# Order of the score matmuls in grouped-query attention: part by part instead of pass by pass

**Trace summary.** The page is one execution under the profiler, slowest core; times in us unless marked ns, Lnnn a source line. Parts: engine busy times, 40 slices in busy tenths (PEclk is TensorE's granted clock), DMA queues, the critical chain, the costliest instruction groups (busy, mean ns, idle before and its releaser), DMA issues. The chain is left out here.

```text
span 2713.9 us, 47159 instructions
## 1 busy us (share of the span) xinstructions
PE 2386.3 (88%) x19349; PEld 2177.9 (80%) x19349; DVE 1444.5 (53%) x2038; ACT 1069.2 (39%) x1753; POOL 335.3 (12%) x347
## 2 busy tenths in 40 slices
PE   5996687888899999989967788895999999999993
PEld 4985465778899999989845667794999999999992
DVE  5577556774422222245665667743555555555556
ACT  4332136673422112143321366633444444444443
POOL 0055333001000000000553330012000000000002
PEclk8998899999899999989988999997999999999996
DMA  5332764703122322222127200025676676567664
GB/s 209 94 85 45 203 209 160 248 1 94 47 78 59 90 78 63 59 57 87 56 53 205 90 6 1 1 63 194 181 231 204 181 230 207 173 196 238 196 183 163
DMA packets 453116, 340.49 MB, mean 125 GB/s; under 512 B 90961, under 2 KB 421151, under 8 KB 451935
## 3 DMA queue, kind: packets, MB, share of 16 engines
q1 hardware_dynamic: 436383, 277.43, 35.2%
q10 hardware_dynamic: 11520, 41.95, 4.8%
q0 software_dynamic: 5056, 18.88, 1.8%
HBM read 287.68 MB, written 50.53 MB: 125 GB/s over the span
## 5 line engine op out<-in xcount | busy, mean ns | idle before, releaser
L2360 PE MATMUL ps<-h_hi,w_hi 128*128 128x256 f32 x1408 | 399.5, 284 | 1.6 <-DVE h_lo L2506 1.6
L2360 PE MATMUL ps<-h_hi,w_lo 128*128 128x256 f32 x1408 | 399.0, 283 | 0.0
L2360 PE MATMUL ps<-h_lo,w_hi 128*128 128x256 f32 x1408 | 399.0, 283 | 0.0
L2514 DVE TENSOR_TENSOR w_lo<-w_raw,w_hi 128x2048 fp32r<-128x2048 f32 (+1 forms) x180 | 309.1, 1756 | 119.0 <-ACT w_hi L2409 119.0
L2360 PEld LDWEIGHTS ps<-h_hi,w_hi 128*128 128x128 f32 x1408 | 270.6, 192 | 4.7 <-issue 2.0
L2360 PEld LDWEIGHTS ps<-h_lo,w_hi 128*128 128x128 f32 x1408 | 270.7, 192 | 2.8
L2360 PEld LDWEIGHTS ps<-h_hi,w_lo 128*128 128x128 f32 x1408 | 270.6, 192 | 0.0
L2409 ACT CAST w_hi<-w_raw 128x2048 fp32r<-128x2048 f32 (+1 forms) x180 | 256.4, 1474 | 0.1
L2747 PE MATMUL ps<-ffn_h_hi,w_hi_ffn 128*128 128x320 f32 x704 | 161.9, 311 | 5.5 <-DVE ffn_h_lo L378 4.2
L2421 ACT ACTIVATE tokens_then_blocks<-ps 128x256 f32<-128x256 f32 x88 | 33.8, 384 | 325.8 <-PE ps L2360 325.7
L2747 PE MATMUL ps<-ffn_h_lo,w_hi_ffn 128*128 128x320 f32 x704 | 161.3, 311 | 0.0
(11 more groups left out here) (447 smaller groups left out, 5478.0 us busy)
## 6 DMA issues: line engine op xcount, KB each, us to landing
w_raw<-in_moe_w_gu SPq DMA_DIRECT2D x182, 512.0 KB, 5.1
w_raw<-in_moe_w_down SPq DMA_DIRECT2D x91, 512.0 KB, 5.9
G_decay<-in_ada_w ACTq DMA_DIRECT2D x54, 512.0 KB, 4.7
w_ahead<-in_ffn_w_gu SPq DMA_DIRECT2D x44, 512.0 KB, 5.3
slots_h<-tm SPq DMA_DIRECT2D x13, 1024.0 KB, 11.2
slots_y<-tm SPq DMA_DIRECT2D x12, 1024.0 KB, 11.3
w_ahead<-in_ffn_w_down SPq DMA_DIRECT2D x16, 704.0 KB, 4.7
oA<-in_ada_w ACTq DMA_DIRECT2D x20, 512.0 KB, 5.5
```

The costliest lines, as they stand in the source:

```text
L2360: mm = pe.matmul(ps[:, j % 2, half * BLK:(half + 1) * BLK], gu(wt, j, half, k), x[:, k, :], start=(k == 0 and n == 0), stop=(k == KC - 1 a ...
L2514: dve.tensor_tensor(wlo[:, q, part], raw[:, q, part], whi[:, q, part].bitcast(F32), ALU.subtract).then_inc(s["lo_d" if down else "lo_u"], 1)
```

**Timings so far.**

- time, median of 3 runs: 2712.31 us (2711.96 to 2715.64)
- the profiled execution: 2715.64 us, of it 2713.9 us in the span of the profile
- PE (TensorE matmul) busy: 2386.3 us, 88%
- PEld (TensorE weight load) busy: 2177.9 us, 80%
- DVE (VectorE) busy: 1444.5 us, 53%
- ACT (ScalarE) busy: 1069.2 us, 39%
- first matmul of a B part (L1712): 108 matmuls, median 280 ns
- second matmul of a B part (L1714): 108 matmuls, median 324 ns
- 458 to 520 us, B units of layer 0: PE 57.27 us busy, DVE 42.25, ACT 38.77, granted clock 1.00
- 1575 to 1662 us, B units of layer 1: PE 77.36 us busy, DVE 55.92, ACT 54.55, granted clock 0.98

**Computes.**

```python
def gqa_attend(q, k, v):
    B, T = q.shape[:2]
    qg = q.reshape(B, T, KV_B, H_B // KV_B, HEAD_DIM)

    def blk(qi):
        s = jnp.einsum('bqkgd,bskd->bkgqs', qi, k).astype(jnp.float32) * (HEAD_DIM ** -0.5)
        p = jax.nn.softmax(s, axis=-1).astype(v.dtype)
        return jnp.einsum('bkgqs,bskd->bqkgd', p, v)

    return sweep_query_blocks(blk, qg).reshape(B, T, B_W)
```

**Change tried.** In a score tile of a B unit, the matmuls were issued pass by pass: the 128-row matmul of the 512-key part, that of the 256-key part, then the 64-row matmul of each part. Now they are issued part by part: both matmuls of the 512-key part, then both of the 256-key part. The C units and the one-part context tile issue the same instructions in the same order as before.

```diff
                         qs = slice(t * P, (t + 1) * P)
-                        parts = [(ps[:, 2 * (n % 2) + (a - k0) // 512, 0:min(512, k1 - a)], slice(a, min(a + 512, k1)))
-                                 for a in range(k0, k1, 512)]
-                        if kind == "B":
-                            g = h // 3
-                            r = slice(g * HD, g * HD + HD)
-                            for out, ks in parts:
-                                pe.matmul(out, qB[:, h, qs], kB[:, g, ks], start=True, stop=False)
-                            for out, ks in parts:
-                                mm = pe.matmul(out, qB[r, h, qs], kBlo[r, ks], start=False, stop=True)
-                        else:
-                            c = 2 * h + m
-                            for out, ks in parts:
-                                mm = pe.matmul(out, qC[0:RC, c, qs], kC[0:RC, c, ks], start=True, stop=True)
+                        for a in range(k0, k1, 512):
+                            b = min(a + 512, k1)
+                            out = ps[:, 2 * (n % 2) + (a - k0) // 512, 0:b - a]
+                            if kind == "B":
+                                g = h // 3
+                                r = slice(g * HD, g * HD + HD)
+                                pe.matmul(out, qB[:, h, qs], kB[:, g, a:b], start=True, stop=False)
+                                mm = pe.matmul(out, qB[r, h, qs], kBlo[r, a:b], start=False, stop=True)
+                            else:
+                                c = 2 * h + m
+                                mm = pe.matmul(out, qC[0:RC, c, qs], kC[0:RC, c, a:b], start=True, stop=True)
                         mm.then_inc(s["scores"], 1)
```

**Estimate beforehand.** The prediction took TensorE, nearly always at work in the grouped-query scores, as the bound. 48 x 0.27 = 13.0 us more, less about 1 us for the first units, left 12 us and 2724.5 us, range 2718 to 2729 us.

**After the run.** Slower: a run takes 0.64% more time than it did.

| | before | after |
|---|---|---|
| time, median of 7 runs | 2715.64 us (2710.09 to 2724.96) | 2735.58 us (2730.99 to 2738.31) |
| ratio, after to before | | 1.0064, 95% interval 1.0046 to 1.0083 |
| the profiled execution | 2715.64 us | 2742.78 us |
| PE busy | 2386.3 us | 2413.4 us |
| DVE busy | 1444.5 us | 1447.2 us |

The kernel is slower by 0.64%, which is 17.4 us of 2715.64 (12.5 to 22.5 by the interval); the two medians themselves lie 19.9 us apart. The forecast of +12 us had the direction and the cause, and 2735.58 us lies above its range.

A forecast was written before the change was run, and what follows sets the result against it.

The forecast's parts named there:

- 48 tiles: Score tiles with two key parts: 6 units x 4 query blocks x 2 layers, each getting one more pair of shape changes.
- the price of one pair of changes: In a 768-key grouped-query score tile, one pair of 128-row/64-row shape changes was claimed to cost TensorE 0.27 us.
- Nearly all of it reaches the end: Of 13.0 us more on TensorE, nearly all lengthens the kernel, as late scores delay minimum, exponential, transposes and splits.
- about 1 us had been taken off for both: First unit of each layer has no predecessor to hold up: about 1 us off 13.0, leaving 12 us.
- The way to no change: TensorE's waits for VectorE, 5.0 us in one layer, swallow 10 of 13 us: 2715.3 us; chance within 0.2% 0.09.

**Why the prediction had the cause right and the size wrong.**

The forecast was +12 us (2724.5 us, range 2718 to 2729) from 48 tiles at 0.27 us for one more pair of shape changes each. The kernel was slower by 0.64%, 17.4 us, with medians of 2735.58 against 2715.64 us. Of the 11.1 us between forecast and measurement 3.3 us are the starting point: the forecast stood on 2712.31 us, the median of three runs of the kernel before.

**The main cause.** The new order alternates stationary operands of 128 and of 64 rows: four changes of shape per 768-key tile instead of two. At each, the next weight load doesn't run under the matmul before it (the weight load sits idle for up to 0.25 us, ended by nothing that the profile shows, and then starts together with its own matmul). The tile went from 0.99 to 1.37 us, and with the same order, banks and columns but a second operand of 128 rows it took 0.71 us, with one of 96 rows 0.72 us. So it is the 64-row shape, neither the order by itself nor two matmuls in a row into one PSUM bank. The Trainium skill, "TensorEngine Tiling (Array Packing)", section Tiling Modes, says that changing the tiling mode drains the engine, and lists row tiles of 128, 64 and 32 rows. The trace agrees for the step between 128 and 64 rows: the next weight load sits idle for up to 0.25 us. An operand of 96 rows behaved as one of 128: no idle load. The Trainium skill, "TensorE: Matmul & The Clock Gate", section Step-by-step: what each phase is for, says that weight loads are pulled ahead of matmuls in flight where their row groups don't conflict or they go to the background buffer. Between operands of 96 and 128 rows the loads did start 0.23 us ahead of their own matmuls.

**The step that failed: the price of one pair of changes.** The prediction took it as 0.99 - 2 x 0.36 = 0.27 us: a tile of the kernel before, from its first matmul to the start of the next work, less two tiles of the differential group, which have no change of shape. The pair that the new order adds cost 0.39 us. The yardstick was right (two times 0.36 is 0.72, and the tile without a change took 0.71). But the interval ended at the start of the work behind the tile, and the second change is not paid by then: that work's own weight load is exposed, so its first matmul holds up the next one. The timeline of TensorE shows it on a tile with value products behind it. Before:

```profile
484.28 0.59 PE L1712 MATMUL ps<-kB,qB 128*128 128x512 f32 x2
484.80 0.62 PE L1714 MATMUL ps<-kB_lo,qB 64*128 64x512 f32 x2
485.35 0.39 PE L1756 MATMUL ps<-p_hi,vB 128*128 128x256 f32 x1
485.57 0.28 PE L1756 MATMUL ps<-p_lo,vB 128*128 128x256 f32 x1
```

With a second operand of 128 rows:

```profile
480.60 0.47 PE L1712 MATMUL ps<-kB,qB 128*128 128x512 f32 x1
...
481.38 0.28 PE L1754 MATMUL ps<-p_hi,vB 128*128 128x256 f32 x1
481.50 0.28 PE L1754 MATMUL ps<-p_lo,vB 128*128 128x256 f32 x1
```

To the first value product it is 1.07 against 0.78 us, 0.29 us apart; from there to the second 0.22 against 0.12 us, another 0.10. Together 0.39 us. After the change the additional pair stands wholly inside the tile, and the same kind of tile shows all of it:

```profile
478.73 0.48 PE L1712 MATMUL ps<-kB,qB 128*128 128x512 f32 x1
479.14 0.50 PE L1713 MATMUL ps<-kB_lo,qB 64*128 64x512 f32 x1
479.56 0.38 PE L1712 MATMUL ps<-kB,qB 128*128 128x256 f32 x1
479.88 0.38 PE L1713 MATMUL ps<-kB_lo,qB 64*128 64x256 f32 x1
480.19 0.39 PE L1754 MATMUL ps<-p_hi,vB 128*128 128x256 f32 x1
```

480.19 - 478.73 = 1.46 us, 0.39 more than 1.07.

The tile from which the price was read has four 128-column transposes behind it, as three of the four tiles of a unit have, and there this explains only half. To the value product behind the transposes, before and then with a second operand of 128 rows:

```profile
481.96 0.51 PE L1712 MATMUL ps<-kB,qB 128*128 128x512 f32 x2
...
483.36 0.36 PE L1756 MATMUL ps<-p_hi,vB 128*128 128x256 f32 x1
```

```profile
484.22 0.40 PE L1712 MATMUL ps<-kB,qB 128*128 128x512 f32 x1
...
485.29 0.36 PE L1754 MATMUL ps<-p_hi,vB 128*128 128x256 f32 x1
```

That is 1.40 against 1.07 us: a pair whose second change stands ahead of transposes cost 0.33 us, of which 0.06 falls behind the start of the next work. The added pair has its second change ahead of a 256-column score matmul, and it cost 0.39 us here too (484.72 - 482.94 = 1.78 us after the change; 0.39 by the medians of the 30 such tiles). Why a change ahead of the transposes is cheaper is not shown. So the prediction took the price of one place in the order for that of another, and did not see all of it.

48 x 0.39 = 18.7 us where the prediction had 13.0. With this term its own sum would have been 2712.31 + 18.7 - 1 = 2730.0 us, above its range. Of the 5.6 us from there to 2735.58 the starting point is 3.3; the other 2.3 us were not traced to a step.

**Nearly all of it reaches the end: right.** The period of a unit grew from 13.10 to 14.67 us, four times 0.39. The first unit of a layer hides some of it, as was forecast, but more: in layer 1 it grew by 0.40 us only, and that layer's stretch by 8.24 us, not by 24 x 0.39 = 9.4. So 1.1 us were hidden in that layer, where about 1 us had been taken off for both. Twice 8.24 is 16.5 us, inside the measured interval of 12.5 to 22.5 us.

**The way to no change: did not happen.** By that way TensorE's waits for VectorE's splits were to swallow 10 us. Over the whole trace they were 23.2 + 23.0 = 46.2 us before and 23.6 + 23.2 = 46.8 us after. The wait is no slack: VectorE reaches the split after the minimum of a score tile, and that minimum waits for the score. One such minimum and the TensorE work that waits for the split behind it, before:

```profile
485.46 0.96 DVE L1844 TENSOR_REDUCE tm<-ps 128x1 f32<-128x768 f32 x1 [0.50 <-PE ps L1714]
...
487.16 0.63 PE L1738 MATMUL ps<-cst,tm 128*128 128x128 f32 x4 [0.76 <-DVE p_lo L1849]
```

After:

```profile
494.96 0.96 DVE L1842 TENSOR_REDUCE tm<-ps 128x1 f32<-128x768 f32 x1 [0.89 <-PE ps L1713]
...
496.66 0.63 PE L1736 MATMUL ps<-cst,tm 128*128 128x128 f32 x4 [0.76 <-DVE p_lo L1847]
```

TensorE goes on 1.70 us after the start of the minimum in both kernels, after the same wait of 0.76 us, and the minimum starts 0.39 us later after the tile's first matmul (1.57 instead of 1.18 us). Two readings support it. With the order of the two matmuls turned round in the second part (64 rows, then 128, so again two changes per tile), TensorE was busy for 12.19 us of a unit against 12.04 before, but the scores were ready 0.2 us later per tile, and the unit took 13.60 instead of 13.10 us. And with a second operand of 128 rows, so no change of shape at all, TensorE was busy for 10.37 us of a unit, 1.67 us less than before, and the period fell only by 1.06, because the waits for the splits rose from 1.06 to 1.67 us. How much of the 17.4 us is TensorE's own work and how much the later scores was not separated further: in the changed kernel both grew by the same 0.39 us per tile.

**What to carry to other kernels.**

Group matmuls by the height of their stationary operand: going from 128 rows to 64 and back cost 0.33 to 0.39 us per pair here, about three times the 0.12 us from a 256-column matmul to the next one in an undisturbed row. When such a price is read from a timeline, the interval has to run on until the pace is back to normal, past the start of the next instruction, since an exposed weight load is paid in part behind it, and the price holds for the place where it was read: what stood behind the second change made 0.06 us of difference. And a wait is not slack that a delay can use up when the engine it waits for is itself held up by the delayed result.

**What the runs showed that was not expected.**

A 96-row stationary operand between 128-row ones cost next to nothing (0.72 us per tile, against 0.71 with 128 rows), so 32 more rows are cheaper than a 64-row shape: with a second operand of 96 rows the kernel took 2702.26 us and the kernel before 2711.52 us, ratio 0.9966 (0.9948 to 0.9983). That run shows the price of the shape alone: 96 rows instead of 64 change which products enter the scores. Rows of zeros, which would leave the scores as they are, were not run.

The place of a change of shape matters beside the number of changes: with the second change moved from behind the tile's last matmul to ahead of it, the kernel was slower by 0.31% (0.09 to 0.52%) than the kernel before, with two changes per tile in both.
